# First FFN of a hybrid decoder step: the down products of chunks 1 to 18 in pairs by Strassen's product, low parts on GpSimd

## The chip, the cores and the metric

The kernel runs on the 8 cores of one Trainium2 chip. The metric is the device time of the slowest core in microseconds. Each core works on its own; nothing is exchanged. TensorE (PE in the profile) multiplies, VectorE (DVE), ScalarE (ACT) and GpSimd (POOL) do the elementwise work, SyncE (SP) issues the loads. POOL cannot read PSUM, where matmuls put their results.

## The reference, cut to what matters

Two layers, a pooling mixer and latent attention, each followed by a SwiGLU FFN; 1024 prompt tokens, 16 meta tokens and 64 sample tokens, model width 1024.

```python
def swiglu(h, w_gate, w_up, w_down):          # D_MODEL = 1024, D_FF = 2816
    return (jax.nn.silu(h @ w_gate) * (h @ w_up)) @ w_down

for i in range(DEPTH):                        # i = 0: pool mixer, i = 1: MLA
    ...
    hp = layer_norm(ALPHA * hp + mix_p, ln_g[i, 0], ln_b[i, 0])
    hp = layer_norm(ALPHA * hp + swiglu(hp, ffn_w_gate[i], ffn_w_up[i], ffn_w_down[i]), ln_g[i, 1], ln_b[i, 1])
```

The change is in the first layer's `@ w_down`. All data are float32.

## The kernel before, in words

Every core computes the first layer for all 1024 prompt tokens (8 tiles of 128 rows, held in XR) and a tail of 24 rows (its 8 sample tokens and the 16 meta tokens), since the second layer's keys need every token; later it attends only for its own tile. After the pooling mixer and a LayerNorm comes the first FFN, then the latent rows, the queries, attention, the output map and the second FFN for the own rows.

**Precision.** A product of the first FFN is made of three fast fp32r matmuls (split_product, L499 to 503): high by high, high by low and low by high. For each operand ScalarE copies the value to fp32r (the high part) and POOL subtracts this from the raw value (the low part). weight_low (L2167) is POOL's step for the gate and up weights, half_low (L2210) for hidden values, down_low (L2206) for down weights.

**The FFN loop.** D_FF is cut into NF = 22 chunks n of 128. In each chunk gate_up(n, p) (L627) runs for the two halves p of the tokens, 256 columns for p = 0 and 268 (with half of the tail) for p = 1. It is already a Strassen-like scheme: 29 blocks of three matmuls in nine steps, four sums of weight blocks (weight_sum, L1650, on VectorE, written where the low parts will stand) and sums of inputs. Steps 2, 3, 4 and on need low parts of different weight pieces. PE waits once ahead of step 1 for the first piece (a11) of its chunk and ahead of step 2 for all five. VectorE combines the partial results (odd_first, odd_gate, hidden), ScalarE applies SiLU. Then down(n, p) (L665) multiplies the hidden chunk (128 x 1024 tokens, HH and HL) with the down weights (128 x 1024, WDH and WDL): per tile two halves of 512 columns, three matmuls each. PSUM banks 4 to 7 take these in turn and VectorE adds each half to XR (add_down, L1766, L1784). The tail takes four small matmuls with 256 columns (L683).

**Order on each engine.** All orders are written out by hand. PE: gate_up(n, 0), tiles 4 to 7 and the tail of down(n-1), gate_up(n, 1), tiles 0 to 3 of down(n). So 24 down matmuls stand between any two gate_up halves. The weights of chunk n+1 are prepared during gate_up(n, 1): weight_sum 0 to 2 wait for PE's step 6 and weight_sum 3 for step 7, high_sums (L1196) copies three sums, high_gate (L1206) waits for step 7, high_up (L1211) for step 9; POOL makes low parts in the order a11, s1 and s3, s2 and s4 (768 columns each), gate, up (640 each), then those of the hidden values. RAWG (gate and up, two loads of 512 KB) and RAWD (down) are single buffers; SP loads the next contents once the low parts of the old are made.

**The end of the first FFN.** After gate_up(21, 1) SP loads WDQ, WUQN, WUQP and WUKT (6 MB), then, when all low parts are made, COS, SIN, COSQ, SINQ, PERM and GKV with the semaphore late_in (L457, L458). PE runs down(21, 0 to 8) with the tail sum after p = 3, turn1(0) after p = 4, turn1(1) after p = 6, and then latent_rows(0) and on. ScalarE runs std1(0), norm1(0), then the copy MKEYS<-MSTAGE (L1407 to L1410), std1(1), norm1(1), std1(2), high1(0). VectorE runs adds(0, 1), stats1(0), adds(2), scales1(0), adds(3), add_tail, stats1(1), scales1(1) (needs ScalarE's std1(1)), a copy of BKV, adds(4), stats1(2), adds(5), low1(0) (needs high1(0)), scales1(2), adds(6, 7), low1(1), stats1(3), adds(8). POOL issues eight gathers of cache pages (L2270) and then computes XQ and the rotary keys; DVE, POOL and PE wait for late_in where they first use a table.

Of the kernel before, what the change touches and what calls it, by code (L numbers as in the profile page):

```python
# [14 lines left out]
F32 = mybir.dt.float32  # L15
# [9 lines left out]
P = 128  # L25
# [52 lines left out]
DOWN_ORDER = (0, 1, 2, 3, TAILSLOT, 4, 5, 6, 7)  # L78
# [30 lines left out]

def piece_cols(t):  # L110

    return slice(P * (t // 2 % 2), P * (t // 2 % 2) + P)
# [7 lines left out]
def hybrid_trunk(nc, a):  # L120
    ctx = ExitStack()
    with ctx:
        BASE = 16512
# [19 lines left out]
        def sem(name):  # L143
# [20 lines left out]
        (C1, U2, U3, C22), _ = run_of(  # L164
            SPARE - 7040, ("C1", [P, WIDTH[1]], F32), ("U2", [P, WIDTH[1]], F32), ("U3", [P, WIDTH[1]], F32),
            ("C22", [P, WIDTH[1]], F32), end=SPARE)

        T3 = place("T3", [P, QUARTER], F32, size([P, NT, D], F32))

        RAWD = place("RAWD", [P, D], F32, size([P, NT, D], F32) + 4 * QUARTER)  # L170
        WKB = place("WKB", [P, NPL, ROW], F32, size([P, NT, D], F32) + 4 * QUARTER + 4 * D)
# [6 lines left out]
        HH0_FROM = SPARE + 2 * sum(X_SIZE)  # L178
        (XH1, XL1, XH0, XL0, HH, HL, WDH, WDL, RAWG, WGH, WGL, MOWN), _ = run_of(
            SPARE, ("XH1", [P, XSLOTS, WIDTH[1]], F32R), ("XL1", [P, XSLOTS, WIDTH[1]], F32R),  # L180
# [3 lines left out]
            ("MOWN", [P, P], F32))  # L184
        XH, XL = (XH0, XH1), (XL0, XL1)
        XL_AT = (HH0_FROM - X_SIZE[0], SPARE + X_SIZE[1])
# [3 lines left out]
        X0_AT = SPARE + 2 * X_SIZE[1]  # L190
# [84 lines left out]
        def chunked(b, r):  # L275
# [4 lines left out]
        x_in = [sem(f"x_in{t}") for t in range(NPROMPT)]  # L280
        scale_in, scale_mm = sem("scale_in"), sem("scale_mm")
        halo_in, band_in, tail_in, ident_in, table_in, mask_in, gain_in = [sem(n) for n in (
            "halo_in", "band_in", "tail_in", "ident_in", "table_in", "mask_in", "gain_in")]
        pool_w_in = [sem(f"pool_w_in{g}") for g in range(NG)]
        copied_out, rows_out, y_out, dup_in = sem("copied_out"), [sem("own_rows_out"), sem("tail_rows_out")], sem("y_out"), sem(
            "dup_in")
# [7 lines left out]
        gu_in, dn_in = sem("gate_up_in"), sem("down_in")  # L294
        gu_high, gu_low, dn_high, dn_low = sem("gu_high"), sem("gu_low"), sem("dn_high"), sem("dn_low")
# [5 lines left out]
        tail_sum, tail_row = sem("tail_sum"), sem("tail_row")  # L301
# [29 lines left out]
        ring_in = [sem(f"ring_in{k}") for k in range(NRING)]  # L331
        gate_up1_mm, silu1, hid1, down1, rescaled = [sem(n) for n in (
            "gate_up1_mm", "silu1", "hid1", "down1", "rescaled")]
# [5 lines left out]
        def down_index(n, p, half):  # L339
            return PER * n + 2 * p + half  # L340
# [33 lines left out]
        def _(sp):  # L374
# [6 lines left out]
            def load_down(n):  # L381
                load(RAWD[:], a["w_down"][n], dn_in)


            load(PSC[:], a["pool_scale"], scale_in)
            load(XR[:, 0, :], a["x_tiles"][0:P, :], x_in[0])
# [5 lines left out]
            for t in range(1, 4):  # L392
                load(XR[:, t, :], a["x_tiles"][t * P:(t + 1) * P, :], x_in[t])
# [3 lines left out]
            for t in range(4, NPROMPT):  # L397
                load(XR[:, t, :], a["x_tiles"][t * P:(t + 1) * P, :], x_in[t])
# [16 lines left out]
            load(a["o_pool_prompt"], a["x_tiles"][P - STATE:P, :], copied_out)  # L415
            load(a["o_pool_sample"][0:STATE - NEW, :], a["pool_state"][NEW:STATE, :], copied_out)
            load(a["o_pool_sample"][STATE - NEW:STATE, :], a["x_new"], copied_out)

            load(MOWN[:], a["c_mask_own"], mask_in)
# [6 lines left out]
            load_down(0)  # L426
            load(WKB[:], a["w_dkv"][:, 2 * KS:DC, :], wk_in)

            def load_next_down(n):

                sp.wait_ge(dn_low, n)
                sp.wait_ge(down_mm, PER * (n - 1) + 2 * DOWN_ORDER.index(TAILSLOT) + 2)
                load_down(n)

            for n in range(1, NF):
                if n >= 2:
                    sp.wait_ge(gu_low, 5 * n - 1)
                    for m in (0, 1):
                        load_gate_up(n, m)
                    load_next_down(n - 1)  # L440

            sp.wait_ge(gu_low, 5 * NF - 1)
            load(WKA[:], a["w_dkv"][:, 0:2 * KS, :], wk_in)
            load_next_down(NF - 1)
            sp.wait_ge(product_mm, product(NF - 1, 0, STEPS))
            load(MSTAGE[ROPE:P], a["c_mask_keys"], mask_in)
# [7 lines left out]
            sp.wait_ge(hid_low, 4 * NF)  # L454
            sp.wait_ge(hid_tail, 2 * NF)
            for dst, name in ((COS, "c_cos"), (SIN, "c_sin"), (COSQ, "c_cosq"), (SINQ, "c_sinq"), (PERM, "c_perm")):
                load(dst[:], a[name], late_in)  # L457
# [12 lines left out]
            sp.wait_ge(tail_sum, 1)  # L470
# [12 lines left out]
            for n in range(NF):  # L483
# [5 lines left out]
                load(RING[k][:], a["w_ffn1"][n], ring_in[k])  # L489
            sp.wait_ge(ln_shifted, 2 * DC)  # L490
            load(a["o_y_own"], YT[:], y_out)
            sp.wait_ge(y_out, 16)
            sp.wait_ge(copied_out, 48)
# [4 lines left out]
        def _(pe):  # L498
# [35 lines left out]
            def pool_windows(t):  # L534

                b = band_bank(t)
                if t < TAILSLOT:
                    pe.wait_ge(x_in[t], 16)
# [88 lines left out]
            def gate_up(n, p):  # L627
# [3 lines left out]
                if p == 0:  # L631
                    pe.wait_ge(gu_low, 5 * n if n >= 2 else 7)
# [32 lines left out]
            def down(n, p):  # L665
# [11 lines left out]
                if t == 4:  # L677
                    pe.wait_ge(hid_low, 4 * n + 4)
# [1760 lines left out]
```

## Time and profile before

| | us |
|---|---|
| median of 3 runs | 1118.53 |
| lowest, highest | 1117.81, 1266.34 |
| span of the profiled execution, slowest core (5) | 1134.8 |
| shortest core of the same execution (0) | 1115.5 |
| PE busy | 1116.9 |
| DVE, POOL, ACT busy | 659.4, 366.4, 322.4 |

PE is busy by the profile nearly all the time. Matmuls overlap one another, so the distance from start to start is what one costs, and the duration in a row is longer. A row of the timeline has start, length, engine, source line, operation, output<-inputs, shape, count, and in brackets how long the engine had been idle and who ended that.

### The profile page before, as it was taken

What the parts mean: (1) busy time and instruction counts of PE and PEld (TensorE: products, weight loads), DVE (VectorE), ACT (ScalarE), POOL (GpSimd) and SP (SyncE); (2) the same over time, 40 slices, a digit from 0 to 9 for tenths busy, and PEclk for the clock granted to TensorE, in tenths of its full rate; (3) what the DMA queues carried; (4) which work ended last, traced back from release to release, by engine and by line L of the source; (5) the groups of instructions that cost most, each with busy time, mean ns of one, the idle gap of its engine ahead of it and who ended that gap; (6) DMA issues with size and microseconds to landing.
All of it is one profiled execution on the core that took longest, in us unless ns stands there. A gap on an engine that the chain in (4) does not pass through costs nothing.

```text
span 1134.8 us, 19457 instructions; the slowest of 8 cores (1115.5 to 1134.8 us)
## 1 busy us (share of the span) xinstructions
PE 1116.9 (98%) x7837; PEld 1031.4 (91%) x7837; DVE 659.4 (58%) x1227; ACT 322.4 (28%) x675; POOL 366.4 (32%) x302
## 2 busy tenths in 40 slices
PE   9999999999999999999999999999899999999997
PEld 7988999999999999999999999999789978999997
DVE  2578565665556556655655665566666555464444
ACT  2454222222122222222222222122546533230001
POOL 1685334443343444324344443334644000000000
PEclk9888889999999999999999999999999999999999
DMA  9210111101111111111111101111530320299930
GB/s 265 54 44 25 56 57 38 57 26 51 56 57 57 47 48 42 34 56 57 57 57 38 56 20 57 57 57 63 191 108 11 97 90 1 80 331 346 346 122 21
DMA packets 21326, 94.49 MB, mean 83 GB/s; under 512 B 4012, under 2 KB 5204, under 8 KB 17780
## 3 DMA queue, kind: packets, MB, share of 16 engines
q1 hardware_dynamic: 20852, 91.93, 24.9%
q0 software_dynamic: 384, 1.31, 0.4%
q8 instruction: 62, 1.02, 0.4%
q14 instruction: 28, 0.23, 0.1%
HBM read 92.48 MB, written 0.87 MB: 82 GB/s over the span
## 4 chain that ended last, share of the span: by engine, by line
PE 96%; DVE 2%; issue 1%; another core or an unknown queue 0%; ACT 0%; DVEq 0%
PE ps L501 24%; PE ps L503 23%; PE ps L502 23%; PE ps L1069 7%; PE ps L566 3%; PE ps L1080 3%; PE ps L551 2%; PE ps L992 1%; PE ps L508 1%; PE ps L683 1%; PE ps L928 1%; PE ps L805 1%; PE ps L754 1%; DVE XR L1784 1%; PE ps L898 0%
## 5 line engine op out<-in xcount | busy, mean ns | idle before, releaser
L501 PE MATMUL ps<-XH,WGH 128*128 128x256 f32 (+1 forms) x1282 | 369.0, 288 | 0.9 <-DVE C L1728 0.9
L502 PE MATMUL ps<-XL,WGH 128*128 128x256 f32 (+1 forms) x1282 | 367.8, 287 | 0.0
L503 PE MATMUL ps<-XH,WGL 128*128 128x256 f32 (+1 forms) x1282 | 367.6, 287 | 0.0
L501 PEld LDWEIGHTS ps<-XH,WGH 128*128 128x128 f32 x1282 | 248.0, 193 | 2.8 <-DVE XL L1611 1.1
L502 PEld LDWEIGHTS ps<-XL,WGH 128*128 128x128 f32 x1282 | 248.2, 194 | 1.7
L503 PEld LDWEIGHTS ps<-XH,WGL 128*128 128x128 f32 x1282 | 248.2, 194 | 0.0
L1784 DVE SCALAR_TENSOR_TENSOR XR<-XR,ps 128x512 f32<-128x512 f32 x352 | 232.2, 685 | 5.9 <-remote 2.3
L501 PE MATMUL ps<-WDH,HH 128*128 128x512 f32 x352 | 142.1, 404 | 5.4 <-DVE XR L1784 5.4
L503 PE MATMUL ps<-WDH,HL 128*128 128x512 f32 x352 | 138.8, 394 | 0.0
L502 PE MATMUL ps<-WDL,HH 128*128 128x512 f32 x352 | 138.4, 393 | 0.0
L1736 DVE TENSOR_TENSOR U<-C,ps 128x256 f32<-128x256 f32 (+1 forms) x42 | 17.9, 427 | 165.1 <-PE ps L503 165.1
L2170 POOL TENSOR_TENSOR WGL<-WGF,WGH 128x768 fp32r<-128x768 f32 x40 | 73.5, 1862 | 86.2 <-ACT WGH L1113 86.2
L2208 POOL TENSOR_TENSOR WDL<-RAWD,WDH 128x1024 fp32r<-128x1024 f32 x22 | 53.1, 2412 | 137.0 <-ACT WDH L1113 137.0
L2214 POOL TENSOR_TENSOR HL<-U,HH 128x256 fp32r<-128x256 f32 x44 | 33.5, 762 | 193.4 <-ACT HH L1113 193.4
L501 PEld LDWEIGHTS ps<-WDH,HH 128*128 128x128 f32 x352 | 67.0, 190 | 28.6 <-issue 8.8
L2170 POOL TENSOR_TENSOR WGL<-RAWG,WGH 128x640 fp32r<-128x640 f32 (+1 forms) x61 | 84.1, 1398 | 0.0
L1069 PE MATMUL ps<-XQ,RING 128*128 128x136 f32 x672 | 81.3, 279 | 0.0
L503 PEld LDWEIGHTS ps<-WDH,HL 128*128 128x128 f32 x352 | 67.1, 191 | 14.5
L1069 PEld LDWEIGHTS ps<-XQ,RING 128*128 128x128 f32 x672 | 79.4, 190 | 0.0
L502 PEld LDWEIGHTS ps<-WDL,HH 128*128 128x128 f32 x352 | 67.1, 191 | 12.2
L1113 ACT ACTIVATE C<-ps 128x256 f32<-128x256 f32 (+1 forms) x42 | 16.4, 390 | 215.8 <-PE ps L503 215.8
L1113 ACT ACTIVATE WGH<-WGF 128x1152 fp32r<-128x1152 f32 (+1 forms) x42 | 35.2, 839 | 97.2 <-DVE WGF L1661 97.1
(298 smaller groups left out, 1610.4 us busy)
## 6 DMA issues: line engine op xcount, KB each, us to landing
RING<-w_ffn SPq DMA_DIRECT2D x22, 1536.0 KB, 16.7
RAWG<-w_gate_up SPq DMA_DIRECT2D x44, 512.0 KB, 4.7
RAWD<-w_down SPq DMA_DIRECT2D x22, 512.0 KB, 4.1
XR<-x_tiles SPq DMA_DIRECT2D x8, 512.0 KB, 15.9
WO<-w_o SPq DMA_DIRECT2D x8, 512.0 KB, 12.0
WDQ<-w_dq SPq DMA_DIRECT2D x1, 2048.0 KB
WUQN<-w_uq_nope SPq DMA_DIRECT2D x1, 2048.0 KB
PW<-pool_w SPq DMA_DIRECT2D x4, 256.0 KB, 8.6
```

The lines of the kernel that those rows point to most:

```text
L501: pe.matmul(out, w[0], x[0], start=start, stop=False, skip_group_check=resumed)
L502: pe.matmul(out, w[0], x[1], start=False, stop=False, skip_group_check=resumed)
L503: return pe.matmul(out, w[1], x[0], start=False, stop=stop, skip_group_check=resumed)
L551: ins = pe.matmul(ps[:, b + c // 4, (c % 4) * P:(c % 4) * P + r], x[:, c * P:(c + 1) * P], w[:, c // 2, 0:r], start=True, stop=True)
L566: ins = pe.matmul(bank2(4, r)[:, g * GC:(g + 1) * GC], PLT[:, t % 2, 2 * g + j, 0:r], PW[:, g, j, :], start=(j == 0), stop=(j == 1))
L1069: ins = pe.matmul(ps[:, 2 * m + n % 2, 0:NQ], w[:, DC * m + c, :], XQ2[:, c, :], start=(c == 0), stop=(c == DC - 1))
L1080: ins = pe.matmul(ps[:, 4 + b, at:at + NQ], w[:, 2 * DC + o, :], H1[:, n % 2, :], start=(n == 0 and at == 0), stop=False)
L1113: return act.activation(out, in_, ACT.Copy, scale=scale)
L1784: dve.scalar_tensor_tensor(XR[:, t, ds], XR[:, t, ds], ALPHA if n == 0 else 1.0, ps[:, b + half, :], ALU.mult, ALU.add).then_inc(added, 1)
L2170: pool.tensor_tensor(WGL[:, lo:hi, :], raw, WGH[:, lo:hi, :].bitcast(F32), ALU.subtract).then_inc(gu_low, 1)
L2208: pool.tensor_tensor(WDL[:], RAWD[:], WDH[:].bitcast(F32), ALU.subtract).then_inc(dn_low, 1)
L2214: pool.tensor_tensor(HL[:, part, :], raw[:, 0:2 * P].rearrange("p (k n) -> p k n", n=P), HH[:, part, :].bitcast(F32), ALU.subtract).then_i ...
```

## The change

Chunks 1 to 18 are taken as nine pairs m = (2m+1, 2m+2). The hidden values of a pair form a 2 x 2 block matrix (even and odd tiles by the two chunks), the down weights another (the two chunks by the two halves of 512 columns). Winograd's form of Strassen's product needs seven block products (down_step, each 4 tiles x 3 matmuls of 512 columns) where the plain form has eight. Chunks 0, 19, 20 and 21 (PLAIN) stay as they were.

- VectorE writes hidden values to AH in place of U3 and C22 (kept), makes four sums of hidden blocks (hidden_sum) and four of down blocks (down_sum), 512 columns each, both inputs in SBUF, and adds 28 results per pair in place of 32. Two of the seven products go to four extra accumulators E0 to E3 and are folded into XR at chunks 20 and 21 (fold).
- ScalarE makes 7 left and 7 right high parts of 512 columns per pair (left_split, right_split); POOL makes the 14 low parts.
- PE: the order is set by down_after. Odd n from 3: gate_up(n, 0), step 1, tail of n-1, step 2, gate_up(n, 1), steps 3, 4. Even n from 4: gate_up(n, 0), steps 5, 6, tail of n-1, gate_up(n, 1), step 0 of the next pair. Chunk 2: the tail of chunk 1, then step 0. Chunk 0's down tiles run as 4 after chunk 0, 2 and 2 with the tail in chunk 1.
- The low parts of up and gate are counted apart (gu_low_late) and come in the order up, gate; PE waits for up ahead of step 2, gate ahead of step 3, the sums ahead of step 4.
- RAWD holds two chunks; SP loads a pair's two down blocks during the even chunk before it.
- Semaphores are merged: slot_in, written_out, table_in takes MOWN, and late_in takes MSTAGE in place of mask_in.
- BASE goes from 16512 to 2176 and dynamic_dma_scratch_size becomes 2048; T3 starts from the tail rows by four small copies.

```diff
+PAIRS = 9
+PLAIN = (0,) + tuple(range(2 * PAIRS + 1, NF))
+DSTEPS = 7
+D_LEFT = (0, 4, 1, 5, 1, 0, 4)
+D_RIGHT = ((0, 0), (1, 0), (0, 1), (1, 0), (0, 0), (0, 1), (1, 1))
+D_RESUMED = (False, True, False, True, False, False, True)
...
 # SP
-            load(MSTAGE[ROPE:P], a["c_mask_keys"], mask_in)
+            load(MSTAGE[ROPE:P], a["c_mask_keys"], late_in)
...
 # PE, gate_up
-                    pe.wait_ge(gu_low, 5 * n + 4)
+                    if n >= 2:
+                        pe.wait_ge(gu_low_late, late_lows(n, 1))
+                    else:
+                        pe.wait_ge(gu_low, 9)
...
+                if p == 0 and n >= 2:
+                    pe.wait_ge(gu_low_late, late_lows(n, 2))
...
+                elif p == 0:
+                    pe.wait_ge(gu_low, pool_lows(n, 3))
...
+            def down_step(m, i):
+                g = down_step_index(m, i)
+                s = g % 2
+                pe.wait_ge(left_low, g + 1)
+                pe.wait_ge(right_low, g + 1)
+                for j in D_ORDER[i]:
...
+                        pe.wait_ge(step_added, step_done(*divmod(g - 1, DSTEPS), j))
...
+                    half = slice(HALFD * s, HALFD * s + HALFD)
+                    split_product(ps[:, 4 + j, :], (HH[:, 4 * s + j, :], HL[:, 4 * s + j, :]), (WDH[:, half], WDL[:, half]),
+                                  not D_RESUMED[i], True, D_RESUMED[i]).then_inc(step_mm, 1)
...
+            def down_after(n, p):
+                if n == 0:
+                    for k in range(4) if p == 1 else ():
+                        down(0, k)
+                elif n == 1:
+                    for k in ((4, 5), (6, 7, 8))[p]:
+                        down(0, k)
+                elif n == 2 and p == 0:
+                    pair_tail(1)
+                elif n <= 2 * PAIRS + 2:
+                    m = (n - 3) // 2 if n % 2 else (n - 4) // 2
+                    if n % 2 and p == 0:
+                        down_step(m, 1)
+                        pair_tail(n - 1)
+                        down_step(m, 2)
+                    elif n % 2:
+                        down_step(m, 3)
+                        down_step(m, 4)
+                    elif p == 0:
+                        down_step(m, 5)
+                        down_step(m, 6)
+                        if n - 1 <= 2 * PAIRS:
+                            pair_tail(n - 1)
+                    elif n <= 2 * PAIRS:
+                        down_step(m + 1, 0)
...
 # ScalarE, after norm1(0)
-            act.wait_ge(mask_in, 32)
-            act.wait_ge(hid_low, 4 * NF)
+            act.wait_ge(late_in, 16 * 7)
+            act.wait_ge(hid_low, hid_before(NF - 1) + 4)
             act.wait_ge(hid_tail, 2 * NF)
+            act.wait_ge(tail_mm, 2 * PAIRS + 1)
             copy(MKEYS[ROPE:P], MSTAGE[ROPE:P]).then_inc(late_ready, 1)
...
 # VectorE, at the head of chunk n
+                    if stepping and odd:
+                        down_sum(m, 0)
+                        down_sum(m, 1)
+                    elif stepping:
+                        hidden_sum(m, 2)
+                        hidden_sum(m, 3)
+                        down_sum(m, 3)
+                    if not odd and n <= 2 * PAIRS:
+                        hidden_sum(n // 2 - 1, 0)
...
 # POOL, chunk n
+                if stepping and odd:
+                    for i in (1, 2, 3):
+                        both_low(m, i)
+                elif stepping:
+                    left_low_part(m, 5)
+                    left_low_part(m, 6)
+                    right_low_part(m, 5)
+                    right_low_part(m, 6)
...
                     low_a11(n + 1)
+                    if stepping and odd:
+                        both_low(m, 4)
+                    elif not odd and n <= 2 * PAIRS:
+                        both_low(n // 2 - 1, 0)
                     low_s1_s3(n + 1)
                     low_s2_s4(n + 1)
-                    low_gate(n + 1)
-                    low_up(n + 1)
+                    late_low(n + 1, 0)
+                    late_low(n + 1, 1)
...
-    nc = bacc.Bacc("TRN2", target_bir_lowering=False, num_devices=1)
+    nc = bacc.Bacc("TRN2", target_bir_lowering=False, num_devices=1, dynamic_dma_scratch_size=2048)
```

## Rows read from the trace of the kernel before

**Rows 1.** The page: busy time by engine, then the chain that ended last.
```profile
PE 1116.9 (98%) x7837; PEld 1031.4 (91%) x7837; DVE 659.4 (58%) x1227; ACT 322.4 (28%) x675; POOL 366.4 (32%) x302
...
PE 96%; DVE 2%; issue 1%; another core or an unknown queue 0%; ACT 0%; DVEq 0%
```

**Rows 2.** The waits of PE: who released it, us in total, times, longest.
```profile
PE ps L501 <- DVE XR L1784: 5.7, 5, 2.8
```

**Rows 3.** Cores: span and mean granted clock.
```profile
core 0: 1115.5 us, clock 0.997
core 5: 1134.8 us, clock 0.972
```

**Rows 4.** Chain in order of time: start, us, what (two tails in a row).
```profile
427.42 0.57 PE ps L683 x8
460.25 0.57 PE ps L683 x8
```

**Rows 5.** Timeline of PE around the end of gate_up(n, 1).
```profile
411.37 0.40 PE L501 MATMUL ps<-WDH,HH 128*128 128x512 f32 x1
...
416.82 0.28 PE L501 MATMUL ps<-XH,WGH 128*128 128x256 f32 x1
...
417.89 0.30 PE L501 MATMUL ps<-XH,WGH 128*128 128x256 f32 x1
```

**Rows 6.** Timelines of DVE, ACT and POOL, the same stretch.
```profile
409.18 0.55 DVE L1661 TENSOR_TENSOR WGF<-WGF,RAWG 128x384 f32<-128x384 f32 x1
...
412.60 5.11 DVE L1784 SCALAR_TENSOR_TENSOR XR<-XR,ps 128x512 f32<-128x512 f32 x8
...
409.76 1.17 ACT L1113 ACTIVATE WGH<-WGF 128x1152 fp32r<-128x1152 f32 x1 [4.81 <-DVE WGF L1661]
...
411.01 3.68 POOL L2170 TENSOR_TENSOR WGL<-WGF,WGH 128x768 fp32r<-128x768 f32 x2 [4.24 <-ACT WGH L1113]
414.62 3.13 POOL L2170 TENSOR_TENSOR WGL<-RAWG,WGH 128x640 fp32r<-128x640 f32 x2
417.69 0.76 POOL L2214 TENSOR_TENSOR HL<-U,HH 128x256 fp32r<-128x256 f32 x1
```

**Rows 7.** Timelines of DVE and POOL at 105 to 110 us.
```profile
105.02 0.99 DVE L1619 TENSOR_TENSOR XF<-XF,XE 128x804 f32<-128x804 f32 x1
106.05 3.06 DVE L1621 TENSOR_TENSOR XE<-XE,XF 128x804 f32<-128x804 f32 x1
...
105.42 2.83 POOL L2237 TENSOR_TENSOR WGL<-RAWG,WGH 128x1024 fp32r<-128x1024 f32 x1 [3.00 <-ACT WGH L1113]
108.22 1.48 POOL L2214 TENSOR_TENSOR HL<-U,HH 128x256 fp32r<-128x256 f32 x1
```

**Rows 8.** DMA issues with KB and us to landing; POOL's timeline at the last landing.
```profile
COS<-c_cos SPq DMA_DIRECT2D x1, 144.0 KB, 20.3
...
GKV<-mla_g_kv SPq DMA_DIRECT2D x1, 128.0 KB, 22.7
...
835.86 0.32 POOL L2290 TENSOR_TENSOR KT<-KVR,COS 128x64 f32<-128x64 f32 x1 [4.03 <-DMA GKV<-mla_g_kv]
```

**Rows 9.** Timelines of ACT, DVE and POOL after the last gate_up.
```profile
812.70 1.08 ACT L1113 ACTIVATE MKEYS<-MSTAGE 64x1050 bf16<-64x1050 f32 x1
815.73 0.29 ACT L1126 ACTIVATE SD<-MV,EPS 24x1 f32<-24x1 f32 x1 [1.95 <-DVE MV L1565]
...
821.80 1.43 DVE L1784 SCALAR_TENSOR_TENSOR XR<-XR,ps 128x512 f32<-128x512 f32 x2 [2.33 <-remote]
...
812.12 0.95 POOL L2270 DMA_INDIRECT CR<-cache,IDX  x1 [0.28 <-issue]
```

**Rows 10.** Timeline of PE in the same stretch: a restart and latent_rows(0).
```profile
822.54 0.50 PE L501 MATMUL ps<-WDH,HH 128*128 128x512 f32 x1 [2.80 <-DVE XR L1784]
822.88 0.39 PE L502 MATMUL ps<-WDL,HH 128*128 128x512 f32 x1
...
827.22 0.39 PE L501 MATMUL ps<-WKH,ZH 128*128 128x320 f32 x1 [0.21 <-DVE XR L1784]
```

More of the change, by code:

```diff
@@ L329, in hybrid_trunk @@
             "row_mean", "rows_centred", "skip_sum", "skip_mean", "skip_centred")]
[L331 to L333 removed]
+        gate_up1_mm, hid1, down1, rescaled = [sem(n) for n in (
+            "gate_up1_mm", "hid1", "down1", "rescaled")]
         LN1_AT = NT
@@ L663, in gate_up, with tail_product @@
                 product_blocks(n, p, 2, WPU, XB + KS, NPL, False).then_inc(product_mm, 1)
+            def tail_product(n, b):
+                pe.wait_ge(hid_tail, 2 * n + 2)
+                pe.wait_ge(dn_in[raw_half(n)], 16 * (n // 2 + 1))
+                for g in range(4):
+                    ins = pe.matmul(ps[TAILPAD * g:TAILPAD * (g + 1), b, 0:QUARTER], HT[:, n % 2, :],
+                                    RAWD[:, raw_half(n), QUARTER * g:QUARTER * (g + 1)], start=True, stop=True)
+                return ins
@@ new lines, in down_after @@
+            def down_after(n, p):
[23 more added lines that the diff above has]
+                        down_step(m + 1, 0)
+                    else:
+                        for k in range(NT):
+                            down(n - 1, k)
+                elif p == 0:
+                    for k in range(NT):
+                        down(n - 1, k)
@@ L700, in _ @@
                     gate_up(n, 0)
-                    for p in range(4, NT):
-                        down(n - 1, p)
+                down_after(n, 0)
                 if n == 0:
@@ L707, in _ @@
                 if n < NF - 1:
-                    for p in range(4):
-                        down(n, p)
+                    down_after(n, 1)
             def turn1(i):
@@ L1315, in _ @@
             for n in range(1, NF):
+                odd = n % 2
+                m = (n - 3) // 2 if odd else (n - 4) // 2
+                stepping = 3 <= n <= 2 * PAIRS + 2 and m >= 0
                 copy_first(n, 0)
@@ L1344, in _ @@
                 silu_own(n, 1)
+                if stepping and odd:
+                    both_split(m, 4)
+                elif not odd and n <= 2 * PAIRS:
+                    both_split(n // 2 - 1, 0)
                 high_sums(n + 1)
@@ L1812, in _, with listed_adds, each @@
             second_sum_up()
+            def listed_adds(adds):
+                for add in adds:
+                    add_step(*add)
+            def each(m, i):
+                return [(m, i, j) for j in D_ORDER[i]]
             for n in range(NF):
+                odd = n % 2
+                m = (n - 3) // 2 if odd else (n - 4) // 2
+                stepping = 3 <= n <= 2 * PAIRS + 2 and m >= 0
                 if n >= 1:
+                    if stepping and odd:
+                        down_sum(m, 0)
+                        down_sum(m, 1)
+                    elif stepping:
+                        hidden_sum(m, 2)
[3 more added lines that the diff above has]
+                        hidden_sum(n // 2 - 1, 0)
+                    if n == NF - 1:
+                        fold(0, True)
+                        fold(1, True)
                     odd_first(n, 0)
@@ L1823, in _ @@
                     hidden(n, 0)
-                    for p in range(4, NT):
-                        add_down(n - 1, p)
+                    if n == 1:
+                        add_down(0, 4)
+                        add_down(0, 5)
+                    elif n == 2:
+                        add_pair_tail(1)
+                    elif stepping and odd:
+                        add_steps(m, 1)
+                        add_pair_tail(n - 1)
+                        add_steps(m, 2)
+                    elif stepping:
+                        add_steps(m, 5, 6)
+                        if n - 1 <= 2 * PAIRS:
+                            add_pair_tail(n - 1)
+                    else:
+                        for p in range(NT):
+                            add_down(n - 1, p)
                     if n == NF - 1:
@@ L1829, in _ @@
                 if n >= 1:
+                    if stepping and odd:
+                        hidden_sum(m, 1)
+                        down_sum(m, 2)
+                    if n == NF - 2:
+                        for j in range(4):
+                            fold(j, False)
+                    if n == NF - 1:
+                        fold(2, True)
+                        fold(3, True)
                     odd_first(n, 1)
```

529 lines of the change are left out of this document (401 added, 128 removed).

## The prediction

> **What bounds the kernel now.** I read the page first: TensorE's matmuls cover 98% of the span and POOL only 32% [rows 1]. The chain that ended last says the same more strictly, 96% of it is PE [rows 1], and in the list of waits PE's largest entry is 5.7 us, all of it after 800 us [rows 2]. So matmul work taken out counts in full, if whatever feeds PE keeps up. Second, clocks: the profiled core 5 ran at 0.972 in 1134.8 us, core 0 at 0.997 in 1115.5 us [rows 3]; the latter stands 3 us below the median of 1118.5 us. My sums are made in the trace's full-clock stretches and are differences, so I add them to the median (against the profiled core's own span they read 1134.8 + the same).
>
> Third, one chunk in the chain in order of time: the tail product recurs every 32.83 us [rows 4]. In the PE timeline the chunk's second half ends with 24 down matmuls of 512 columns from 411.37 to 416.82, that is 0.227 us each, and the next chunk's nine first matmuls of 256 columns go to 417.89, 0.119 us each [rows 5]. The instruction's own duration (0.39) overlaps its neighbours and is not its price.
>
> Fourth, what feeds PE at this border. Call t0 the end of the second gate_up (411.37). ScalarE's copy of three weight sums ends at 410.93, and POOL then works without a gap: two low parts of 768 columns to t0+3.32, two of 640 columns to t0+6.38 [rows 6]. PE's 10th matmul, the first that needs all of them, starts at t0+6.52 [rows 5]. **The present border is hidden by 0.14 us only**: 5.45 us of down work plus 1.07 us of first blocks just cover POOL.
>
> **What is removed.** Two chunks need 96 down matmuls now; seven products of 4 tiles by 3 need 84. 9 pairs x 12 x 0.227 = **-24.5 us**. Tail products stay 22. No count on PE rises.
>
> **What is put in its place at the even border.** PE's order (down_after) is: odd chunk 2 products after the first gate_up and 2 after the second; even chunk 2 after the first and *one* after the second. So ahead of each odd chunk PE has 12 x 0.227 = 2.72 us of down work, not 5.45. The chain in front of the weights is not shortened: weight_sum still waits for product 6, the copy for the sums, POOL for the copy. The change reorders it (up before gate) and lets PE wait for each piece. PE would reach the up blocks at t0+2.72+1.07 = 3.79 and, 6 matmuls on, the gate blocks at 4.51. POOL gives up at t0+3.32+1.53 = 4.85 and gate at 6.38 [rows 6]. The delay is what the last piece leaves: 6.38 - 4.51 = 1.87 us, plus about 0.1 for the release and 0.1 for a restart (after a wait the first matmul takes 0.50 and the next starts 0.34 later, not 0.23 [rows 10]): 2.1 us.
>
> Then the eight new sums on VectorE (four of hidden halves, four of down weights), each with two SBUF inputs of 512 columns, about 0.68 us by the 384-column sum's 0.55 [rows 6]. At 106.05 such an instruction, 0.99 us long one row earlier, took 3.06 because POOL was inside its own until 108.25; and POOL's next low part of 256 columns took 1.48 [rows 7], double the 0.76 of the same in the steady part [rows 6]. They take turns: a sum waits for POOL's instruction to end, and POOL's next waits for the sum. At the even border VectorE's adds of the one product end near t0+3.85, inside POOL's up part; down_sum 0 waits to 4.85, runs, and pushes the gate part by some 0.5 us. So the even border costs **2.6 us** (1.9 without restart and turns; 3.5 if both down sums and the part in progress cost their full length). By the Trainium skill, "GPSIMD Engine Reference", section "Key points", GpSimd shares its SBUF interfaces with VectorE, with contention when VectorE's instruction has two SBUF inputs. By that rule the trace agrees (3.06 for 0.99), and an even border would be 2.6 with it and 2.1 without. Nine even chunks (2 to 18): 9 x 2.6 = **+23.4 us**. The border of chunk 1 to 2 gets three down tiles and a tail, about 3.3 us instead of 5.45: **+1.8**.
>
> At the odd border 24 matmuls remain. But POOL still has the fourth product's two low parts (about 1.25 us each by its 1.53 for 640) when weight_sum comes due, so the sums start some 0.6 us late and the gate part ends near t0+7.0 where PE needs it at 7.24; after it the four VectorE sums take turns with POOL and end about when the first add on a gate_up bank is due. I take 0.3 us for each of nine: **+2.7** (0 to 9).
>
> **Covered.** Per pair VectorE gains 8 sums and loses 4 adds of 0.64 to 0.69 us, some 3 us in 65; POOL has about 33 us of low parts in 65; ScalarE's 14 copies of 512 columns replace 8 of 256 and 2 of 1024. The operands of a product are ready over 1 us before PE comes to it: the tightest, product 5's, follow from POOL's four parts after the gate part, near 8 us into an even chunk, against 10.4. Banks 4 to 7 are drained by adds at 0.64 us for 0.68 us of matmuls, as now. The plain chunks 19 to 21, the folds and the two moved bias rows stand beside 11 us of down work; their cost is 0, and some 2 us if that cover failed. SP's two extra down loads go out behind the gate and up load and have 8 us to land.
>
> **A wait at the end.** The diff folds mask_in into late_in. ScalarE's copy of MKEYS now waits late_in 16 x 7, all of COS to GKV, where before it waited for MSTAGE. SP issues these behind WDQ, WUQN and two more, 6 MB, in one queue: COS took 20.3 us to land and GKV 22.7 [rows 8]. POOL's first rope step waited for GKV to 835.86 [rows 8], unseen by PE. But ScalarE ran the MKEYS copy at 812.70 and std1(1) at 815.73 [rows 9]. Queued behind it are std1(1), norm1(1), high1(0); VectorE's program blocks on std1(1) in scales1(1), ahead of adds 4 to 8; PE then blocks on those adds at p = 6, and on turn1(1) and latent_rows. Now: copy at 835.8, std1(1) at 836.9. From std1(1) PE's latent_rows(0) is 827.22 - 815.73 = 11.5 us away [rows 9, 10], which includes a wait of 2.33 for an unnamed source; without it 9.2. PE starts at 846.1 to 848.4 instead of 827.22: **+19.3 us** (near the low end, as that wait can pass while VectorE is stopped anyway). PE is busy throughout afterwards, so nothing absorbs it. Bounds: 14 if the gathers hold back and leave the queue 4 to 5 us earlier, 24 if more instructions wait behind the bulk. By the Trainium skill, "DMA: Bandwidth & Descriptors", section "Queues, rings and completion order", each DMA engine takes its descriptors in ring order; by that rule the small tables cannot pass the 6 MB, and the trace agrees (20.3 us for 144 KB).
>
> **The sum.** -24.5 + 23.4 + 1.8 + 2.7 + 19.3 = +22.7; 1118.5 + 22.7 = **1141 us**.
>
> **Rivals.** *R1, even borders hidden:* the weight chain does not reach PE (POOL comes earlier than I think). Then -24.5 + 19.3 = -5, 1113 us. Against it: every piece is a measured row, with 0.14 us to spare today. 7%. *R2, the late wait costs little* (tables land in a few us, or the stall is made up): -24.5 + 27.9 = +3, 1122 us. Against it: rows 8. 12%. *R3, the other side, the full Strassen gain:* POOL's chain stays hidden and so does the late wait: 1118.5 - 24.5 = 1094 us. Its point of decision is the even border: it needs POOL's gate part by t0+4.5, not 6.4, and faster by 2% needs that in at least eight of nine borders. 5%. *R4, more on POOL:* the scratch for descriptors falls to 2048 bytes; eight gathers, now 0.95 us each with 0.28 between, the second of them at 812.1 [rows 9], may each wait for the one before. As long as POOL stands still for the late tables anyway (now to 835.86, then some 12 us more before PE needs its results) nothing of it shows; an estimate from these rows is some 38 us for the eight, 4.8 each, and beyond that it delays own_cols and the ropes and so PE, by 8 us for each further us. Or turn-taking costs 3.5 at even and 1 at odd borders: -24.5 + 31.5 + 9 + 2 + 21 = +39. 1150 to 1165 us. 18%. My forecast holds 58%, own range 1131 to 1150.
>
> **How the numbers follow.** About 2% (22.4 us, bounds 1096 and 1141) is what can be told from no change. The forecast's centre lies on the upper bound, so I give half of its 58% to each side. Slower: 29 + 18 = 47; same: 29 + 7 + 12 = 48, less a little as unforeseen waits only add; faster: 5. I state 49, 45, 6. Range for 8 in 10: leaves out R1, R3 and the far end of R4: 1120 to 1160.
>
> **What would show it.** In the trace of the changed kernel: PE idle released by POOL's WGL ahead of odd chunks only, two short waits of together 2 to 3 us, nine times; pair period near 65.8 us (62.9 if R3); VectorE sums of 512 columns at 0.68 us alone and 1.5 to 2.5 beside POOL; ScalarE idle for some 20 us before the MKEYS copy, released by GKV's DMA, and PE idle about as long, some 12 us after the last gate_up. A pair period under 64 us or a PE pause below 10 us there makes the prediction wrong.

## The result and the profile after

The changed kernel takes **1146.48 us** (median of 4 runs, 1145.11 to 1172.32) where the kernel before takes 1118.44 on the same chip: a ratio of 1.023, 95% interval 1.02 to 1.0261 (the two medians alone give 1.025). It is slower by 28.0 us; 22.7 were predicted. In some executions of every kernel here, the kernel before too, the cores of one die or a pair of cores show a lower granted clock and take longer, so the ratios leave the slow executions out, and below I also give the spans of the undisturbed cores alone.

The page of the kernel after: busy time, granted clock in 40 slices, chain by engine. Then the view of cores.

```profile
PE 1087.3 (95%) x7729; PEld 1001.1 (88%) x7729; DVE 714.2 (62%) x1272; ACT 346.4 (30%) x707; POOL 447.0 (39%) x334
...
PEclk9999999999999999999999999999689999999999
...
PE 79%; POOL 9%; DVE 3%; DMA 3%; ACT 3%; issue 2%; SPq 0%; DVEq 0%; ACTq 0%; POOLq 0%
```

```profile
core 2: 1143.3 us, clock 0.982
...
core 6: 1139.4 us, clock 0.983
```

PE has 108 matmuls fewer and 29.6 us less of busy time, yet the span of core 2 is 27.8 us above that of the full-clock core of before [rows 3]. PE's share of the chain fell from 96% [rows 1] to 79%: where PE followed PE, POOL and DMA now stand between. PE's waits name both places (releaser; us in total, times, longest):

```profile
PE ps L579 <- DVE XR L2149: 21.4, 2, 20.1
PE ps L579 <- POOL WGL L2615: 18.0, 19, 1.0
...
PE ps L579 <- DVE C L1990: 1.1, 1, 1.1
PE ps L579 <- DVE U L1983: 1.0, 1, 1.0
```

Before, the largest entry was 5.7 [rows 2]. The two first entries are the two halves of this case: short waits at the borders (two at each of nine, one more at the border of chunk 1 to 2) and one long wait at the end. The two small ones are in chunk 21.

**An even border.** PE's timeline after the twelve down matmuls (each line: start, us, what, idle before it and its releaser), then POOL and VectorE in the same stretch, and VectorE where POOL is quiet:

```profile
355.60 0.28 PE L579 MATMUL ps<-XH,WGH 128*128 128x256 f32 x1
...
357.75 0.39 PE L579 MATMUL ps<-XH,WGH 128*128 128x256 f32 x1 [0.92 <-POOL WGL L2615]
...
359.70 0.39 PE L579 MATMUL ps<-XH,WGH 128*128 128x256 f32 x1 [0.97 <-POOL WGL L2615]
...
360.61 0.42 PE L579 MATMUL ps<-XH,WGH 128*128 128x256 f32 x1
360.82 0.42 PE L580 MATMUL ps<-XL,WGH 128*128 128x256 f32 x1
...
363.81 0.29 PE L579 MATMUL ps<-XH,WGH 128*128 128x256 f32 x1
```

```profile
352.50 3.69 POOL L2587 TENSOR_TENSOR WGL<-WGF,WGH 128x768 fp32r<-128x768 f32 x2 [2.91 <-ACT WGH L1266]
356.12 3.53 POOL L2615 TENSOR_TENSOR WGL<-RAWG,WGH 128x640 fp32r<-128x640 f32 x2
359.61 1.72 POOL L2628 TENSOR_TENSOR HL<-AH,HH 128x512 fp32r<-128x512 f32 x1
```

```profile
356.46 1.78 DVE L2045 TENSOR_TENSOR RAWD<-RAWD 128x512 f32<-128x512 f32 x1
358.35 1.84 DVE L2049 TENSOR_TENSOR RAWD<-RAWD 128x512 f32<-128x512 f32 x1
...
377.61 0.68 DVE L2054 TENSOR_TENSOR RAWD<-RAWD 128x512 f32<-128x512 f32 x1
```

Two waits, 1.89 us together, as POOL hands over up and then gate. The two sums of down weights (L2045, L2049) lie inside POOL's two parts and take 1.78 and 1.84 us where the same kind takes 0.68 alone, and POOL's two end at 359.65, not at 359.2. The second sum reaches beyond 359.65, and POOL's hidden low part behind it takes 1.72 us, where it takes 1.29 without a sum beside it. Where the clock stays up, the first gate_up of an odd chunk is 12.84 us long, 10.53 before: 2.31 more. Each is read from the gate_up's first matmul to the first one behind it (before, core 0; after, core 2):

```profile
399.55 0.28 PE L501 MATMUL ps<-XH,WGH 128*128 128x256 f32 x1
...
410.09 0.64 PE L683 MATMUL ps<-RAWD,HT 128*32 128x256 f32 x8
```

```profile
422.52 0.28 PE L579 MATMUL ps<-XH,WGH 128*128 128x256 f32 x1
...
435.36 0.40 PE L579 MATMUL ps<-WDH,HH 128*128 128x512 f32 x1
```

At this border, and at two more of the nine, something else follows: from 360.4 to 363.7 the matmuls start 0.21 us apart instead of 0.12. The table of windows shows why (busy us and instructions by engine, then granted clock, DMA share, GB/s):

```profile
356.00:360.00 4.00, 2.11 (x15) 1.70 (x15) 3.90 (x3) 1.42 (x3) 4.00 (x4) 1.00 0.01 4
360.00:364.00 4.00, 4.00 (x23) 4.00 (x22) 0.19 (x1) 1.23 (x3) 2.82 (x3) 0.57 0.42 92
364.00:368.00 4.00, 4.00 (x35) 4.00 (x35) 1.26 (x3) 0.19 (x1) 2.29 (x2) 1.00 0.42 170
```

The granted clock goes to the lower level, 1.2 GHz, after PE was busy for only 2.11 of 4 us, and back to 2.4 GHz some 3.3 us later. That adds 1.48 us (such a gate_up is 14.3 long). On the eight cores together 21 of the 72 even borders are like this, two or three on each core.

**The end.** ScalarE, VectorE and PE after the last gate_up (which ends at 795.13), the landing of the small tables, and the clock:

```profile
795.13 0.40 PE L579 MATMUL ps<-WDH,HH 128*128 128x512 f32 x1
```

```profile
824.15 1.07 ACT L1266 ACTIVATE MKEYS<-MSTAGE 64x1050 bf16<-64x1050 f32 x1 [21.84 <-DMA GKV<-mla_g_kv]
825.25 0.29 ACT L1279 ACTIVATE SD<-MV,EPS 24x1 f32<-24x1 f32 x1
```

```profile
825.57 0.15 DVE L1816 RECIPROCAL RS<-SD 24x1 f32<-24x1 f32 x1 [20.24 <-ACT SD L1279]
```

```profile
827.00 0.79 PE L579 MATMUL ps<-WDH,HH 128*128 128x512 f32 x1 [20.08 <-DVE XR L2149]
827.60 0.63 PE L580 MATMUL ps<-WDL,HH 128*128 128x512 f32 x1
...
835.54 0.31 PE L579 MATMUL ps<-WKH,ZH 128*128 128x320 f32 x1
```

```profile
MSTAGE<-c_mask_keys SPq DMA_DIRECT2D x1, 262.5 KB, 3.5
...
COS<-c_cos SPq DMA_DIRECT2D x1, 144.0 KB, 23.1
...
GKV<-mla_g_kv SPq DMA_DIRECT2D x1, 128.0 KB, 22.2
```

```profile
812.00:832.00 20.00, 5.00 (x17) 3.71 (x18) 6.23 (x14) 3.97 (x6) 0.43 (x1) 0.50 0.54 180
```

This is the chain of the prediction row by row: GKV's DMA, the copy of MKEYS, std1(1), VectorE's reciprocal behind it, PE behind VectorE. The data that the copy needs, MSTAGE, had landed 3.5 us after its issue. From the end of the last gate_up to latent_rows(0), at 835.54, it is 40.41 us; on the full-clock core of before it is 19.46. On the other cores of after it is 37.5 to 40.7. Core 0 of before:

```profile
788.51 0.40 PE L501 MATMUL ps<-WDH,HH 128*128 128x512 f32 x1
...
807.97 0.38 PE L501 MATMUL ps<-WKH,ZH 128*128 128x320 f32 x1 [0.22 <-DVE XR L1784]
```

**Where 27.8 us come from** (core 2 after, core 0 before): 108 matmuls of 0.227 us, -24.5; nine even borders of 2.31, +20.8; three slow-clock stretches of 1.48, +4.4; the border of chunk 1 to 2 (first gate_up 12.25 for 10.53), +1.7; chunk 21, +2.8; some 0.1 a pair elsewhere, +1.0; the end, +20.95; start and tail, +0.7. The pair period is 65.43 us where no slow stretch falls in, and 65.73 before.

### The profile page after: what moved, and what is told of

The parts are those of the page before. It is cut to its first block, busy times and chain, and to the rows that moved or that the text cites. A ratio compares the mean times of both kernels' runs of the same rounds, so it can differ in the third digit from the quotient of the medians.

```text
span 1143.3 us, 19566 instructions; the slowest of 8 cores (1139.4 to 1143.3 us)
## 1 busy us (share of the span) xinstructions
PE 1087.3 (95%) x7729; PEld 1001.1 (88%) x7729; DVE 714.2 (62%) x1272; ACT 346.4 (30%) x707; POOL 447.0 (39%) x334
## 3 DMA queue, kind: packets, MB, share of 16 engines
q8 instruction: 62, 1.02, 0.4%
## 4 chain that ended last, share of the span: by engine, by line
PE 79%; POOL 9%; DVE 3%; DMA 3%; ACT 3%; issue 2%; SPq 0%; DVEq 0%; ACTq 0%; POOLq 0%
PE ps L579 20%; PE ps L580 19%; PE ps L581 19%; PE ps L1222 6%; PE ps L1233 3%; POOL WGL L2587 3%; POOL WGL L2615 3%; DMA GKV<-mla_g_kv 2%; PE ps L1145 1%; PE ps L644 1%; ACT WGH L1266 1%; PE ps L755 1%; DMA PW<-pool_w 1%; PE ps L1081 1%; POOL XR L2580 1%
## 5 line engine op out<-in xcount | busy, mean ns | idle before, releaser
L579 PE MATMUL ps<-WDH,HH 128*128 128x512 f32 x316 | 126.7, 401 | 21.4 <-DVE XR L2149 21.4
L2628 POOL TENSOR_TENSOR HL<-AH,HH 128x512 fp32r<-128x512 f32 x63 | 91.0, 1450 | 138.5 <-ACT HH L1266 138.5
L580 PE MATMUL ps<-WDL,HH 128*128 128x512 f32 x316 | 124.5, 394 | 0.0
L581 PE MATMUL ps<-WDH,HL 128*128 128x512 f32 x316 | 124.3, 393 | 0.0
L2078 DVE SCALAR_TENSOR_TENSOR XR<-XR,ps 128x512 f32<-128x512 f32 x180 | 115.8, 683 | 3.6 <-PE ps L581 3.4
L579 PEld LDWEIGHTS ps<-WDH,HH 128*128 128x128 f32 x316 | 60.1, 190 | 37.8 <-DVE XR L2149 23.1
L2637 POOL TENSOR_TENSOR WDL<-RAWD,WDH 128x512 fp32r<-128x512 f32 x63 | 81.1, 1292 | 0.0
L581 PEld LDWEIGHTS ps<-WDH,HL 128*128 128x128 f32 x316 | 60.0, 190 | 13.1
L580 PEld LDWEIGHTS ps<-WDL,HH 128*128 128x128 f32 x316 | 60.1, 190 | 10.5
L2615 POOL TENSOR_TENSOR WGL<-RAWG,WGH 128x640 fp32r<-128x640 f32 x40 | 66.3, 1687 | 0.0
```

The lines of the kernel that those rows point to most:

```text
L579: pe.matmul(out, w[0], x[0], start=start, stop=False, skip_group_check=resumed)
L580: pe.matmul(out, w[0], x[1], start=False, stop=False, skip_group_check=resumed)
L581: return pe.matmul(out, w[1], x[0], start=False, stop=stop, skip_group_check=resumed)
L2078: ins = dve.scalar_tensor_tensor(to, to, 1.0, bank, ALU.mult, ALU.add)
L2615: pool.tensor_tensor(WGL[:, lo:hi, :], raw, WGH[:, lo:hi, :].bitcast(F32), ALU.subtract).then_inc(gu_low_late, 1)
L2628: pool.tensor_tensor(HL[:, part, :], AH[:, left_slot(m, i), 0:HALFD].rearrange("p (k n) -> p k n", n=P), HH[:, part, :].bitcast(F32), ALU. ...
```

## The experiments

Beside the ratio, which is of runs on one chip, stand the spans of the undisturbed cores in the profiled execution, next to 1115.5 us before [rows 3] and 1139.4 to 1143.3 after. Undisturbed cores of before, on the chip of experiments 1 to 3, range from 1113.3 to 1121.8 us, most from 1114 to 1117, so single cores compare to within 2 us or so.

**1. own_wait: the late wait undone in the changed kernel.** MSTAGE's load counts on an early semaphore again, and the places that waited for seven loads on late_in wait for six:

```diff
-            load(MSTAGE[ROPE:P], a["c_mask_keys"], late_in)
+            load(MSTAGE[ROPE:P], a["c_mask_keys"], table_in)
...
-            act.wait_ge(late_in, 16 * 7)
+            act.wait_ge(table_in, 16 * 11)
```

> The changed kernel with one thing undone: MSTAGE is loaded on a semaphore of its own (table_in, one count more) and ScalarE's MKEYS copy waits for that, not for late_in. Nothing else differs. Theory (the late wait holds ScalarE, then VectorE, then PE): the distance from the end of gate_up(21, 1) to latent_rows(0) falls from 40.4 us to the 19.5 to 21.9 of before, the granted clock stays at 1.00 there, and the time falls by 19 to 21 us, to about 1126 us. Rival (the 6 MB of loads would stop PE in this stretch anyway, the copy is only where it shows): falls by under 5 us, to 1142 or more.

Measured: ratio 0.9982 (0.993 to 1.0033); cores 1120.5 to 1122.9. From the end of the last gate_up to latent_rows(0) it is 19.3 us, and ScalarE's two rows are back in their place:

```profile
801.18 1.08 ACT L1266 ACTIVATE MKEYS<-MSTAGE 64x1050 bf16<-64x1050 f32 x1 [0.35 <-PE ps L920]
803.89 0.29 ACT L1279 ACTIVATE SD<-MV,EPS 24x1 f32<-24x1 f32 x1 [1.63 <-DVE MV L1812]
```

The border waits stay as they are (18.1 us in all on core 5). So some 19 to 20 of the 28 us are one wait whose semaphore counts more than its data, and what is left of the change gains nothing: by the ratio it is even with the kernel before, by the undisturbed cores 5 to 7 us longer. The even borders with their slow stretches eat the 24.5 us.

**2. before_late: the same wait put into the kernel before, and nothing else.** (The other waits for late_in count seven loads here.)

```diff
-            load(MSTAGE[ROPE:P], a["c_mask_keys"], mask_in)
+            load(MSTAGE[ROPE:P], a["c_mask_keys"], late_in)
...
-            act.wait_ge(mask_in, 32)
+            act.wait_ge(late_in, 16 * 7)
```

> The kernel before with one part of the change alone: MSTAGE's load counts on late_in and ScalarE's MKEYS copy waits for all seven loads. No Strassen products. Theory: latent_rows(0) starts 18 to 21 us later after the last gate_up, 1118.4 + 20 = about 1138 us. Rival (it costs only with the new loop, through folds or gathers): under 5 us, at most 1123.

Measured: ratio 1.0211 (1.012 to 1.0301); cores 1133.7 to 1138.3, 18 to 23 above 1115.5, and on these cores every gate_up is as long as before. PE on core 4:

```profile
821.15 0.80 PE L501 MATMUL ps<-WDH,HH 128*128 128x512 f32 x1 [19.89 <-DVE XR L1784]
...
828.49 0.38 PE L501 MATMUL ps<-WKH,ZH 128*128 128x320 f32 x1 [0.21 <-DVE XR L1784]
```

Its last gate_up ends at 789.36, so latent_rows(0) follows 39.1 us later, 19.7 more than before (39.1 to 41.2 on the four undisturbed cores). The wait needs nothing of Strassen's product, and nothing behind it absorbs it.

**3. two_ahead: one product more ahead of the odd chunks.** In even chunks the last product and the odd tail move from behind the first gate_up to behind the second (DVE's adds with them), so that 24 down matmuls stand ahead of both borders from chunk 5 on (chunk 3 keeps its 12):

```diff
                     elif p == 0:
                         down_step(m, 5)
-                        down_step(m, 6)
-                        if n - 1 <= 2 * PAIRS:
-                            pair_tail(n - 1)
+                        if n > 2 * PAIRS:
+                            down_step(m, 6)
                     elif n <= 2 * PAIRS:
+                        if m >= 0:
+                            down_step(m, 6)
+                            pair_tail(n - 1)
                         down_step(m + 1, 0)
```

> The changed kernel with another order of the products: step 6 and the tail of chunk n-1 move from behind gate_up(n, 0) to behind gate_up(n, 1) in even chunks 4 to 18, so that two products (24 matmuls) and a tail stand ahead of each odd chunk from 5 on; chunk 2 keeps its one. The late wait stays. Theory (an even border is short of 2.7 us of cover for POOL's weight low parts): the waits of PE for WGL fall from 19 to about 3, odd chunks' first gate_up from 12.84 or 14.3 us to 10.5, the pair period from 65.4 to 63.0, and the time falls by 8 x 2.3 plus the slow-clock stretches behind some borders (up to 1.5 each), 19 to 23 us, to about 1125 us. Rival (the elementwise work that Strassen's form adds is what is short, on VectorE and POOL): other waits of PE take the place, for step operands or banks, and the time falls by under 8 us.

Measured: ratio 1.0082 (1.002 to 1.0145); undisturbed cores 1122.2 to 1127.0, 17 us less than after, where 19 to 23 had been expected. The waits on core 1:

```profile
PE ps L579 <- DVE XR L2151: 21.6, 2, 20.3
PE ps L579 <- DVE XR L2080: 2.9, 8, 0.4
PE ps L579 <- POOL WGL L2620: 2.9, 3, 1.0
```

POOL's entry falls from 18.0 to 2.9 us, the pair period to 63.54, and the slow-clock stretches are gone where the waits are gone: from chunk 5 on the odd chunks' first gate_up takes 10.5 us on all eight cores. Chunk 3, which keeps its two waits, still has a slow stretch on three of them. The new entry, eight times 0.36, is product 0's first tile: its bank is still being added to by the product that now stands right ahead of it.

**4. before_thin: the kernel before, with 12 down matmuls ahead of the odd chunks 3 to 19.** Nothing is taken out or added; two of four down tiles move behind the first gate_up.

```diff
+def ahead(n):
+    return 2 if n % 2 == 0 and 2 <= n <= 18 else 4
...
                 if n < NF - 1:
-                    for p in range(4):
+                    for p in range(ahead(n)):
                         down(n, p)
```

> The kernel before, with nothing of the change but this: ahead of the odd chunks 3 to 19 only two of the four down tiles stand in PE's order (12 of 24 matmuls), the other two follow the odd chunk's first gate_up. No product is taken away, no sum added. Theory (the even border is a matter of how much PE has ahead of the weights' low parts): POOL ends gate and up where it did, 3.4 us before the end of the first block that needs them, so PE now waits for POOL WGL nine times, 2.3 to 2.9 us each: 21 to 26 us slower than before, a ratio near 1.02, and the waits stand in the trace ahead of odd chunks alone. Rival (the waits come from Strassen's own sums on VectorE that take turns with POOL): none of those sums exists here, so no wait and a ratio of 1.00.

Measured: 1148.7 and 1149.3 us in the two undisturbed executions of four, too few for an interval. In the profile, four cores have spans of 1138.3 to 1140.5 us at a clock of 0.997, four have 1145.8 to 1147.5 at 0.988 to 0.993. On core 0:

```profile
PE ps L506 <- POOL WGL L2175: 21.6, 9, 2.4
```

```profile
376.32 0.39 PE L506 MATMUL ps<-XH,WGH 128*128 128x256 f32 x1 [2.40 <-POOL WGL L2175]
```

Nine waits, and first gate_ups of 13.08 us for 10.53: 9 x 2.55 = 23.0 us. One of the nine is 14.56 long, 1.48 more, and the two make up the 24.3 us by which core 0 is longer. This kernel has none of Strassen's work, so **taking the cover away is enough to make the even border's wait**; what the added sums put on top, experiment 5 shows. The border costs 2.55 here and 1.84 in the new kernel without the sums (experiment 5). The difference, 0.71, is as long as six matmuls of 0.12, and the new order runs six between the up and the gate part where the old one waits for both. On cores 1 and 5 six of the nine borders were 14.4 to 14.6 long, on core 6 none: the same fall of the clock, after one wait of 2.40 us.

**5. sums_later_own: own_wait, with the two sums of down weights behind odd_first.** VectorE then has no two-input sum inside POOL's late parts.

```diff
                     if stepping and odd:
-                        down_sum(m, 0)
-                        down_sum(m, 1)
+                        pass
...
                     odd_first(n, 0)
+                    if stepping and odd:
+                        down_sum(m, 0)
+                        down_sum(m, 1)
```

> The changed kernel with its own early semaphore for the key mask (as in own_wait), and with the first two sums of down weights of each pair moved on VectorE behind the first three sums of the odd chunk's first gate_up. VectorE then has no instruction with two SBUF inputs inside POOL's last weight parts. Theory (turn-taking is the smaller part of an even border): POOL's last parts fall back from 1.69 to 1.57 us, the two waits together from 2.31 to 1.9-2.1 us; 2 to 4 us less than own_wait over nine borders. The waits themselves stay. Rival (the turn-taking is the main part of the wait): the two waits fall under 1 us together, some 15 us less than own_wait. Second rival: POOL's low parts of the next products wait for the moved sums, a new wait at step 1 takes the gain back; 0 against own_wait.

Measured: ratio 0.9969 (0.9898 to 1.0039); cores 1112.1 to 1116.8, the best 8.4 us below own_wait's best. PE and POOL on core 1:

```profile
353.36 0.39 PE L579 MATMUL ps<-XH,WGH 128*128 128x256 f32 x1 [0.91 <-POOL WGL L2617]
...
354.87 0.38 PE L579 MATMUL ps<-XH,WGH 128*128 128x256 f32 x1 [0.53 <-POOL WGL L2617]
```

```profile
351.75 3.07 POOL L2617 TENSOR_TENSOR WGL<-RAWG,WGH 128x640 fp32r<-128x640 f32 x2
...
354.77 1.29 POOL L2630 TENSOR_TENSOR HL<-AH,HH 128x512 fp32r<-128x512 f32 x1
```

POOL's two parts take 3.07 us again for 3.53, the second wait falls from 0.97 to 0.53, and the first gate_up is 12.37 for 12.84: 9 x 0.47 = 4.2 us are the turn-taking. I had expected 2 to 4 us for the whole experiment and 1.9 to 2.1 for the two waits; they are 1.44 together, and the whole is 8.4. The other 4.2 came from where neither theory looked: with the shorter second wait the slow stretches nearly vanished, 2 in the 72 borders of the eight cores, where own_wait has 23 in 72. So of the 25.2 us that nine even borders and three slow stretches cost on core 2 of after, some 8.6 (9 x 0.47 and 3 x 1.48) hang on where two sums stand; the other 16.6 are the missing cover.

**6. both and both2: experiments 1 and 3 together.**

> Both of the edits before in one kernel. Theory: the two are independent, 1146 - 20 - 21 = about 1105 us, or 1.2% faster than the kernel before; what is left of the 24.5 us of matmuls removed is then lost at the borders of chunks 1 to 2 and 2 to 3 and in chunk 21 (folds and bias rows, 2.8 us). Rival (elementwise engines short): 1115 us or more.

> The kernel of the run both once more, beside the next one on the same chip: both fixes in the changed kernel (own early semaphore for the key mask, and one product and the odd tail moved from behind the even chunk's first gate_up to behind its second). Theory: as measured there, 1101 to 1105 us on cores that nothing disturbs, 0.986 of before. Rival (that run was a lucky draw): 1.00.

Measured: ratio 0.9864 (0.9777 to 0.9951), and again 0.9886 (0.9793 to 0.9979). The undisturbed cores stand at 1101.2 to 1105.2, the best 38.2 below the best of after: the two effects add up (by the best cores they are 18.9 and 17.2 alone, 36.1 together). This is faster than the kernel before: 1101.2 by 1115.5 us is 14.3 of the 24.5 us taken out. Both intervals lie below 1, and the gain is under 2%.

**7. both_plus and both_plus2: three small edits at what was still idle.** Product 0 in the tile order 2, 3, 0, 1; no wait for POOL's kept low parts in chunk 21's first gate_up; the odd folds one, two, one to a gap.

```diff
-D_ORDER = ((0, 1, 2, 3),) * 2 + ((1, 2, 3, 0),) * 5
+D_ORDER = ((2, 3, 0, 1), (0, 1, 2, 3)) + ((1, 2, 3, 0),) * 5
...
-                if n == NF - 1:
+                if n == NF - 1 and p == 1:
                     dve.wait_ge(hid_low, hid_before(n) + 2 * p)
...
                     if n == NF - 1:
-                        fold(0, True)
                         fold(1, True)
+                        fold(2, True)
...
                         for j in range(4):
                             fold(j, False)
+                        fold(0, True)
                     if n == NF - 1:
-                        fold(2, True)
                         fold(3, True)
```

> The kernel of both with three small edits at what it left idle: product 0 of a pair takes its tiles in the order 2, 3, 0, 1 (the tile whose bank was just added to comes later), the first gate_up of chunk 21 no longer waits for the low parts that POOL keeps of chunk 20, and the folds of the four pair accumulators stand one, two and one to a gap in place of none, two and two. Theory: the nine waits of 0.36 us for VectorE's adds go (3 us), the wait for C22 in chunk 21 (1.1) and half of the one behind the folds (0.5 of 0.94) too: 3 to 5 us less than both, 0.98 of before. Rival (VectorE's queue only moves the waits to the next place): 0 to 1 us.

> The kernel of both_plus once more, in more rounds, since its first interval reached across 1. From the profiles the undisturbed cores stand at 1097 to 1101 us by 1115.5 before: theory 0.985, with the whole interval below 1. Rival (a core is nearly always disturbed in it, and what it saves is lost again): an interval that holds 1.

Measured: 0.9877 (0.9739 to 1.0016), and in the repeat 1103.98 us by 1120.94, **0.9874 (0.983 to 0.9918)**. Core 0 of the second has a span of 1096.6 us; its waits:

```profile
PE ps L579 <- DVE XR L2151: 4.2, 4, 2.6
PE ps L579 <- POOL WGL L2620: 3.0, 4, 1.0
...
PE ps L579 <- DVE U L1985: 1.1, 1, 1.1
```

The eight waits of 0.36 and the one for C are gone; the wait behind the folds was only moved, to chunk 20, whose second gate_up is 12.10 us long for 10.72. The best core is 4.6 us below the best of experiment 6's first run, as the first theory had it; between the ratios no difference can be told.

## Why the prediction was right, and where it missed

Both places and both mechanisms were the ones named, and one cost had no term. The signs that the prediction named are there, but for one size: the two short waits are 1.89 us together, where 2 to 3 had been named. The terms read as follows.

- **What is removed, -24.5:** right. 108 matmuls are gone; with the feeding and the late wait mended, 18.9 of the 24.5 us show (experiment 7, core 0 by core 0).
- **The even border, 2.6:** the mechanism is right, experiments 3 and 4 show it by giving the cover back and by taking it from the kernel before. The size is 2.31. Without turns and restart the working gave 1.87, POOL's gate part at t0+6.38; experiment 5, without turns, has 12.37 - 10.53 = 1.84 and PE's release 6.37 after t0. The turns cost 0.47 (0.5 taken), and **the 0.2 for release and restart do not show** in the length of the gate_up: the matmul after each wait is followed 0.22 us later instead of 0.12, but the last one of the block is followed after 0.12 where it was 0.21 before, ahead of the tail.
- **Not in the sum at all: the clock.** 3 x 1.48 = 4.4 us on core 2, which the prediction had no term for. Of the step "the even border costs 2.6 us" this is what failed: it priced a wait as the time that PE stands still. That the stretches follow from the waits is shown: they go when the waits go (experiment 3), nearly go when the second is cut to 0.53 (experiment 5), and appear in the kernel before when it is given waits (experiment 4, 23 of 72 borders). Why three borders in nine and not the others, which have the same waits to 0.01 us, stays open. The Trainium skill, "TensorE: Matmul & The Clock Gate", section "Part 1: The HAM clock gate", says that the throttled clock is the default and that activity releases it; the row of 0.57 after 2.11 busy us of 4 agrees, while six borders of core 2 with the same waits kept the higher level.
- **The odd border, 0.3 each, +2.7:** missed. The even chunks' first gate_up takes 10.50 us, as before, and PE has no wait there. The working let the weight sums start late behind the fourth product's low parts; some 0.1 us a pair is lost, in the second gate_up of the even chunk (10.81 for 10.72), and no stall.
- **The border of chunk 1 to 2, +1.8:** 1.72.
- **"Covered", 0, and some 2 us if that cover failed:** it failed. In chunk 21 VectorE's sum for C waits for POOL's kept low parts of chunk 20, and two odd folds run beside POOL's low part of the down weights and take 4.56 us, where two took 2.35 ahead of it. PE waits 1.11 and 0.94 us, the two gate_ups are 1.45 and 1.34 longer: 2.8 us. VectorE's rows:

```profile
767.34 0.42 DVE L1990 TENSOR_TENSOR C<-C,ps 128x256 f32<-128x256 f32 x1 [2.33 <-POOL HL L2649]
...
785.24 4.56 DVE L2110 TENSOR_TENSOR XR<-XR,E 128x1024 f32<-128x1024 f32 x2
```

- **The wait at the end, 19.3:** right, and shown from both sides (experiments 1 and 2). It is 20.95 against core 0 of before, 18.55 against core 5, from whose rows it was made and which holds the unnamed 2.33 us. The pause too costs clock: 0.50 in the window of 812 to 832 us, so that from std1(1) to latent_rows(0) it is 10.3 us for the 9.2 taken.
- **R4, gathers held back by the smaller scratch:** refuted. The gaps are 0.30 us on core 2 against the 0.28 read on core 5 of before, but before has 0.30 as well (cores 0, 2 and 4) and own_wait has 0.27 (core 5): the spacing differs by core and not by kernel, and each gather takes 0.95. own_wait, which has the small scratch and no late wait, shows no loss at its end. R4's other half, turns of 3.5 at the even and 1 at the odd borders, is answered by the 2.31 and 0.1. R1 and R3 fall with the eighteen waits, R2 with the 20.1 us.

The sum came out 5.3 us low: the clock (4.4), chunk 21 (2.8), the end (1.65), start, tail and small gaps (1.7) on one side, the even borders (2.6) and odd borders (2.7) on the other. So part of the nearness is luck: terms 10.6 us too low met terms 5.3 us too high.

## What to carry to other kernels

Work that is taken off a saturated engine is also cover for what feeds that engine: before removing it, lay the feeder's end beside the consumer's first need at every place where the removed work stood, and keep the cover even (12 and 24 matmuls ahead of alternate borders cost some 20 us and more with the clock, 24 and 24 some 3). Folding two semaphores into one to save a name makes a wait as late as the latest load that counts on it, here 20 us for data that had landed after 3.5. And a short wait of PE can cost more than its length, since the clock may fall after it.

## What the runs showed of the hardware

- Two waits of 0.92 and 0.97 us within 3 us, or one of 2.40, were followed in some borders and not in others by 3.3 us at 1.2 GHz, at a price of 1.48 us: 21 of 72 borders after, 23 of 72 in own_wait, 23 of 72 with the single wait. A pair of 0.91 and 0.53 had it in 2 of 72.
- VectorE's sums with two SBUF inputs of 512 columns take 0.68 us alone and 1.78 and 1.84 beside POOL; POOL's parts of 640 columns go from 1.54 to 1.76 in return, and one of 512 from 1.29 to 1.72. Meeting costs both engines, VectorE the more.
- With the descriptor scratch cut to 2048 bytes the eight gathers keep their 0.95 us each and their gaps of 0.27 or 0.30 us, by core, as with the larger one.
